# A hybrid encoder layer: the product with the values is issued between the two halves of a head's turned probabilities

## The chip, the cores and the metric

The kernel runs on one core of a Trainium2 chip. The metric is device time in microseconds, taken over whole executions: the median of the runs. One further execution was recorded by the hardware profiler, and every time below that is not called a median comes from that recording, counted from the start of its span.

The engines are called TensorE (PE in the rows, its weight loads PEld), VectorE (DVE), ScalarE (ACT), GpSimd (POOL) and SyncE (SP). Each works through its own queue in order, and they meet through semaphores.

## The reference

One encoder layer is applied with the same weights to a prompt of 1024 tokens and a sample of 256. After a modulated norm and a projection, four parts follow: grouped-query attention (8 heads of 64, 2 key/value heads, so 4 query heads to each), a convolution of width 31 beside it, an output projection, and 16 experts of which each picks its tokens. The change lies in the attention alone:

```python
sc = jnp.einsum('bqkgd,bskd->bkgqs', qblk, k).astype(jnp.float32) * scale
p = jax.nn.softmax(sc, axis=-1)
return jnp.einsum('bkgqs,bskd->bqkgd', p.astype(v.dtype), v)
```

Everything is in fp32.

## The kernel before

Every engine has one hand-written program, and the order of the work is the order in which the lines stand there. Before the attention lie the modulation and the projection of queries, keys, values and convolution input; behind it the output projection, the routing and the experts, which take most of the time.

The attention runs over 20 steps (the list `steps`). A step is 128 query rows of one key/value head and has `QPK` = 4 query heads. The first 16 steps belong to the prompt (two key/value heads, 8 tiles of rows each; 8 key tiles of 128), the last 4 to the sample (2 key tiles). A head is numbered n = 4 s + h over all steps. This is its way through the engines:

- TensorE computes its scores (`scores`, L1204; on the prompt four matmuls of 512 columns) into one of two pairs of banks, by the parity of h.
- VectorE takes the negative maximum of each row (`maximum`, L1700).
- ScalarE takes the exponential with the row's sum (`exponent`, L799), into `probs`, again one of two by parity. That it is done is counted in `probs_ready`.
- TensorE turns the probabilities (`turn_probs`, L1214) in two halves of 4 transposes (1 for the sample): half 0 into bank 4, half 1 into bank 5. All heads share these two banks. A half waits in `turn_bank_free` until the copy of the same half of the head before is done.
- ScalarE copies the halves into `probs_t` (`probs_out`, L808) and counts them in `turn_bank_free`.
- For two heads together TensorE multiplies the turned probabilities with the values (`weigh(s, pair)`, L1227; 32 small matmuls on the prompt, 8 on the sample). Pair 0 (heads 0 and 1) is issued at h = 2 of its own step, pair 1 (heads 2 and 3) at h = 0 of the next. It waits for the copies of both heads.
- The inverses of the sums are taken on VectorE (`invert`, L1720), turned on TensorE (`turn_inv`, L1233), copied by ScalarE (`inv_t_out`, L815), spread over rows by TensorE (`spread_inv`, L1239), copied again (`inv_rows_out`, L821) and multiplied into the result on VectorE (`mix`, L1727).

The scores run two heads ahead: `scores(n + 2)` is issued after the turning of head n, since the exponential of head n must have read that pair of banks.

ScalarE's order in a step decides much. It takes the exponential of the next head first, and then copies the head whose turning is under way:

```python
exponent(n + h + 1, h + 1, nt)
...
if s and h == 1:
    inv_t_out(s - 1)
if s and h == 3:
    inv_rows_out(s - 1)
probs_out(n + h, h, nt)
```

VectorE has the taps of the convolution's last span to do beside the attention (L1602): 6 a step, 2 behind each of three maxima. Behind step 7 ScalarE runs a pass over two finished spans of the convolution (`silu_span`, L774), with a load of another activation table ahead and one behind. In the sample's steps it and VectorE also split the output weights in two parts (L827, L1706) and finish the last span.

SyncE and GpSimd have nothing to do in the attention but wait for its end.

Of the kernel before, what the change touches and what calls it, by code (L numbers as in the profile page):

```python
# [33 lines left out]
P = 128  # L34
# [47 lines left out]
def encoder_layer(nc, x_p, x_s, c_p, c_s, ada_w, ada_b, norm_mix, w_in, q_norm, k_norm, conv_w, conv_b,  # L82
# [13 lines left out]
    def put(name, shape, dt, offset):  # L96
        return nc.alloc_sbuf_tensor_at(name, shape, dt, offset=offset)

    def keep(name, shape, dt=F32):
        n = int(np.prod(shape[1:])) * 4  # L100
        t = put(name, shape, dt, at["small"])
        at["small"] += (n + 31) // 32 * 32
        assert at["small"] <= Z1
        return t

    ident = keep("ident", [P, P])
# [54 lines left out]
    ada2 = [put(f"ada2_{k}", [P, 4 * ADA_BLOCK], F32, ada2_at[k]) for k in range(KC)]  # L161
    c_at = (Z3, Z3 + 4096, Z3 + 10240)
    c_t = [put(f"c_t{i}", [P, CC, n], F32, c_at[i]) for i, (_, n) in enumerate(SPANS)]

    w_out_sb = put("w_out_sb", [P, KC, D], F32, Z1)
    probs = put("probs", [P, 2, SP_TOK], F32, Z1 + 32768)
# [19 lines left out]
    s_hi = put("s_hi", [P, 2, KC, P], F32R, Z2 + 73728)  # L186
    mix_lo = put("mix_lo", [P, CC, TOK], F32R, Z1 + 57344)
    c_lo = [put(f"c_lo{i}", [P, CC, n], F32R, c_at[i]) for i, (_, n) in enumerate(SPANS)]
    logits_t = put("logits_t", [NE, TOK], F32, Z2 + 81920)

# [47 lines left out]
    with ExitStack() as ctx:  # L238
# [3 lines left out]
        def bank(k):  # L242
            return two[k // 2][:, k % 2, :]

        def sem(name):
            return ctx.enter_context(nc.semaphore(name))
# [55 lines left out]
        turned = sem("turned")  # L302
        turn_bank_free = sem("turn_bank_free")
# [135 lines left out]
        HEADS_ALL = STEPS * QPK  # L439
# [571 lines left out]
        def _(pe):  # L1011
# [4 lines left out]
            for c in range(CC):  # L1016
                last = pe.transpose(bank(0)[:, 128 + TAPS * c:128 + TAPS * (c + 1)], taps_row[:, P * c:P * (c + 1)],
                                    ident[0:TAPS, 0:TAPS])
# [117 lines left out]
            def mean(s):  # L1136
                for c in range(CC):
                    pe.wait_ge(conv_done[s], CC * (TAPS - 1) + c + 1)
                    for b, c0, c1 in STAT_BANK[s]:
                        last = pe.matmul(bank(b)[:, 0:c1 - c0], ones[:, :], c_t[s][:, c, c0:c1], start=(c == 0), stop=(c == CC - 1))  # L1140
                last.then_inc(mean_ready, 1)

            def variance(s):
                pe.wait_ge(squared, CC * (s + 1))
                for c in range(CC):
                    for b, c0, c1 in STAT_BANK[s]:
                        last = pe.matmul(bank(b)[:, 0:c1 - c0], ones[:, :], sq_c[s][:, c, c0:c1], start=(c == 0), stop=(c == CC - 1))
                last.then_inc(var_ready, 1)

            def mod_row(out, row, bias_row, c, n):  # L1150

                m = out.shape[0]
                pe.matmul(out, ident[:, row:row + 1].to_broadcast([P, m]), mod_rows[:, c:c + n], start=True, stop=False)
                for i in range(n // 256):
                    last = pe.matmul(out[:, 256 * i:256 * (i + 1)], ident[0:8, bias_row + i:bias_row + i + 1].to_broadcast([8, m]),
                                     bias_rows[:, :], start=False, stop=(i == n // 256 - 1))
                return last
# [36 lines left out]
            def scores(n):  # L1194

                j, t, t0, nk, _ = steps[n // QPK]
                h = n % QPK
                if n >= 2:
                    pe.wait_ge(probs_ready, n - 1)
                k0 = P * t0  # L1200
                for c in range(0, P * nk, 512):
                    w = min(512, P * nk - c)
                    for part, ks in enumerate((k_hi, k_lo)):
                        last = pe.matmul(two[h % 2][:, c // 512, 0:w], q_st[:, t, j * QPK + h, :], ks[:, j, k0 + c:k0 + c + w],  # L1204
                                         start=(part == 0), stop=(part == 1))
                last.then_inc(scores_ready, 1)

            def turn_probs(n, h, nk):
                pe.wait_ge(probs_ready, n + 1)
                kk = nk // 2  # L1210
                for half in range(2):
                    pe.wait_ge(turn_bank_free, 2 * n + half + 1)
                    for k in range(kk):
                        last = pe.transpose(bank(4 + half)[:, P * k:P * (k + 1)],  # L1214
                                            probs[:, h % 2, P * (kk * half + k):P * (kk * half + k + 1)], ident[:, :])
                    last.then_inc(turned, 1)

            def weigh(s, pair):

                j, t, t0, nk, _ = steps[s]  # L1220
                pe.wait_ge(turn_bank_free, 2 * (s * QPK + 2 * pair + 1) + 4)
                if s >= 2 and pair == 0:
                    pe.wait_ge(mixed, s - 1)
                o = P * pair
                for k in range(nk):
                    for i in range(2):
                        last = pe.matmul(bank(6 + s % 2)[HD * i:HD * (i + 1), o:o + P], v_rows[:, t0 + k, j, :], probs_t[:, k, 2 * pair + i, :],  # L1227
                                         start=(k == 0), stop=(k == nk - 1))
                last.then_inc(weighed, 1)

            def turn_inv(s):
                pe.wait_ge(sums_inverted, s + 1)
                pe.transpose(bank(6 + s % 2)[0:QPK, 256:256 + P], inv[:, s % 2, :], ident[:, :]).then_inc(inv_turned, 1)  # L1233

            def spread_inv(s):
                pe.wait_ge(inv_t_copied, s + 1)
                for h in range(QPK):
                    i, c = h % 2, h // 2
                    last = pe.matmul(bank(6 + s % 2)[HD * i:HD * (i + 1), 256 + P * c:256 + P * (c + 1)], ident[0:QPK, h:h + 1].to_broadcast([QPK, HD]),  # L1239
                                     inv_t[:, :], start=True, stop=True)  # L1240
                last.then_inc(inv_spread, 1)
# [4 lines left out]
            for s, (j, t, t0, nt, l) in enumerate(steps):  # L1246
                n = s * QPK
                for h in range(QPK):
                    turn_probs(n + h, h, nt)
                    if s and h == 2:  # L1250
                        spread_inv(s - 1)
                    if n + h + 2 < HEADS_ALL:
                        scores(n + h + 2)
                    if s and h == 0:
                        weigh(s - 1, 1)
                        turn_inv(s - 1)
                    if h == 2:
                        weigh(s, 0)
                if t0 and j == 0 and l == 0:
                    pe.wait_ge(probs_ready, s * QPK)  # L1260
                    mean(2)
                if t0 and j == 1 and l == 0:
                    variance(2)
# [70 lines left out]
            for i in range(HT):  # L1334
                last = pe.transpose(bank(4)[0:RANKED, P * i:P * (i + 1)], aff_h[:, i, :, :].rearrange("p h e -> p (h e)"), ident[:, :])
# [10 lines left out]
            for t in range(SP_TOK // P, NT):  # L1346
                o = 256 + P * (t - SP_TOK // P)
                last = pe.transpose(bank(7)[0:NE, o:o + P], aff_r[:, t - SP_TOK // P, :], ident[:, :])
# [5 lines left out]
            for j in range(4):  # L1354
                last = mod_row(bank(1)[STRIP * j:STRIP * (j + 1), 0:256], STRIP * (2 + j // 2) + 1, 4 + j, 256 * (j % 2), 256)
# [4 lines left out]
            for i in range(2):  # L1360
                last = pe.transpose(bank(0)[:, 2 * RANKED + NE * i:2 * RANKED + NE * (i + 1)],
                                    top_s4[:, i, :, :].rearrange("e j q -> e (j q)"), ident[0:NE, 0:NE])
# [668 lines left out]
```

## Time and profile before

| | us |
|---|---|
| median of 3 runs | 1592.1 (1590.85 to 1600.15) |
| the profiled execution | 1591.72 |
| its span, first to last instruction | 1589.9 |
| attention, from the first scores to the last spread of inverses | 355.7 to 603 |
| TensorE busy in the span | 1473.2 |
| VectorE busy | 1120.5 |
| ScalarE busy | 794.4 |
| mean granted clock of TensorE | 0.961 of full |

Busy time is the time in which an engine's rows cover the clock; matmuls are pipelined and overlap in the rows, and their ends are modelled. A row of a timeline merges like instructions that follow each other; the brackets at its end give the idle time of its engine just before it and what ended it. A row of the chain of waits is a piece of the path that sets the end, so its time is without overlap. PEclk is TensorE's granted clock as a share of full speed. A row by stretch begins with the stretch and its length, and then has each engine's busy time in it with the count of instructions in brackets. The stretch from 367.60 to 452.00 lies in the prompt's steps 0 to 7, the one from 557.00 to 603.00 holds the sample's steps.

### The profile page before, as it was taken

The numbers are of one execution on the slowest core, as the hardware profiler recorded it, in microseconds if no ns is written. First come the engines' busy times: TensorE is split into PE (matmuls) and PEld (weight loads), VectorE is DVE, ScalarE is ACT, GpSimd is POOL, SyncE is SP. The second block draws the span as 40 slices with busy tenths as digits, with TensorE's granted clock in tenths as the row PEclk, the third lists the DMA queues.
The fourth block names the chain that finished last, engine by engine and source line by source line (L and its number), as shares of the span: only waits on it lengthen the run. The fifth ranks groups of instructions, "written<-read, shape, count | busy, mean of one in ns | idle before, by whom it ended". The sixth has DMA issues, their size and how long they took to land.

```text
span 1589.9 us, 27119 instructions
## 1 busy us (share of the span) xinstructions
PE 1473.2 (93%) x10051; PEld 1083.7 (68%) x10051; DVE 1120.5 (70%) x1594; ACT 794.4 (50%) x1306; POOL 177.9 (11%) x207
## 2 busy tenths in 40 slices
PE   3999999799989988997679999999999999999996
PEld 0777787447878856775257777777777777777774
DVE  0258898897868855436858777878777877777874
ACT  1222232127777764222346656666656666656662
POOL 0022112200000001111010111120111110111110
PEclk9999999899999979999589999999999999999998
DMA  8400001362000001321948898988898988898961
GB/s 318 152 19 27 27 1 54 120 263 94 2 1 1 2 1 66 120 93 67 370 142 265 287 306 283 308 270 286 285 305 290 305 271 287 283 306 288 304 193 17
DMA packets 110562, 281.31 MB, mean 177 GB/s; under 512 B 10533, under 2 KB 12681, under 8 KB 107432
## 3 DMA queue, kind: packets, MB, share of 16 engines
q1 hardware_dynamic: 102824, 259.53, 45.8%
q0 software_dynamic: 7680, 20.98, 5.8%
q8 instruction: 39, 0.64, 0.2%
q14 instruction: 19, 0.16, 0.0%
HBM read 259.51 MB, written 20.97 MB: 176 GB/s over the span
## 4 chain that ended last, share of the span: by engine, by line
PE 81%; DVE 7%; ACT 6%; issue 2%; SPq 1%; POOL 1%; DMA 1%; ACTq 0%; DVEq 0%; POOLq 0%
PE banks L1402 11%; PE banks L1377 10%; PE banks L1382 10%; PE banks L1378 10%; PE banks L1076 9%; PE banks L1087 6%; PE banks L1279 6%; PE banks L1214 4%; PE banks L1204 4%; PE banks L1227 4%; ACT xs_t L950 2%; DVE c_t L1602 2%; PE banks L1302 1%; PE banks L1409 1%; PE banks L1435 1%
## 5 line engine op out<-in xcount | busy, mean ns | idle before, releaser
L1912 DVE TENSOR_TENSOR low<-raw,high 128x1024 fp32r<-128x1024 f32 x384 | 447.9, 1219 | 1.0
L929 ACT ACTIVATE high<-raw 128x1024 fp32r<-128x1024 f32 x384 | 380.4, 1051 | 2.9 <-PEq L1350 2.2
L1602 DVE SCALAR_TENSOR_TENSOR c_t<-a_t,taps,c_t 128x256 f32<-128x256 f32 (+2 forms) x360 | 215.2, 662 | 0.5
L1377 PE MATMUL banks<-high,x_hi 128*128 128x512 f32 x512 | 208.3, 407 | 0.0
L1378 PE MATMUL banks<-high,x_lo 128*128 128x512 f32 x512 | 200.0, 391 | 0.0
L1382 PE MATMUL banks<-low,x_hi 128*128 128x512 f32 x512 | 158.4, 390 | 1.1 <-DVE low L1912 1.1
L1076 PE MATMUL banks<-h_t,w_in_sb 128*128 128x256 f32 x640 | 142.3, 379 | 1.2 <-DVE h_t L1552 1.2
L1076 PEld LDWEIGHTS banks<-h_t,w_in_sb 128*128 128x128 f32 x640 | 120.0, 190 | 16.9 <-issue 1.4
L1700 DVE TENSOR_REDUCE negmax<-banks 128x1 f32<-128x1024 f32 (+1 forms) x80 | 85.0, 1063 | 59.2 <-PE banks L1204 59.2
L1377 PEld LDWEIGHTS banks<-high,x_hi 128*128 128x128 f32 x512 | 96.0, 188 | 32.8 <-issue 13.6
L1402 PE MATMUL banks<-raw,xs_t 128*32 128x256 f32 x2048 | 117.8, 382 | 0.0
L1382 PEld LDWEIGHTS banks<-low,x_hi 128*128 128x128 f32 x512 | 96.0, 188 | 22.5 <-DVE low L1912 1.5
L799 ACT ACTIVATE probs<-banks,negmax 128x1024 f32<-128x1024 f32 (+1 forms) x80 | 79.3, 991 | 60.0 <-DVE negmax L1700 60.0
L1378 PEld LDWEIGHTS banks<-high,x_lo 128*128 128x128 f32 x512 | 96.3, 188 | 17.4
L1377 PE MATMUL banks<-high,hid_hi 128*128 128x512 f32 x256 | 104.2, 407 | 0.0
L1087 PE MATMUL banks<-w_in_sb,h_t 128*128 128x512 f32 (+1 forms) x320 | 104.0, 486 | 0.0
L1378 PE MATMUL banks<-high,hid_lo 128*128 128x512 f32 x256 | 100.0, 391 | 0.0
L1402 PEld LDWEIGHTS banks<-raw,xs_t 128*32 128x32 f32 x2048 | 63.4, 110 | 50.3 <-issue 11.9
L1214 PE MATMUL banks<-ident,probs 128*128 128x128 f32 x544 | 76.9, 282 | 16.0 <-ACT probs_t L808 14.2
L1937 DVE TENSOR_TENSOR hid<-hid,banks 128x512 f32<-128x512 f32 x32 | 22.0, 688 | 96.4 <-ACT hid L937 96.4
L1087 PEld LDWEIGHTS banks<-w_in_sb,h_t 128*128 128x128 f32 x320 | 60.5, 190 | 42.2 <-issue 38.3
L1214 PEld LDWEIGHTS banks<-ident,probs 128*128 128x128 f32 x544 | 63.4, 144 | 26.5 <-ACT probs L799 17.1
(216 smaller groups left out, 2186.9 us busy)
## 6 DMA issues: line engine op xcount, KB each, us to landing
raw<-in_w_gate SPq DMA_DIRECT2D x128, 512.0 KB, 4.5
raw<-in_w_up SPq DMA_DIRECT2D x128, 512.0 KB, 5.9
raw<-in_w_down SPq DMA_DIRECT2D x64, 1024.0 KB, 5.0
ada<-in_ada_w SPq DMA_DIRECT2D x24, 1024.0 KB, 8.5
w_in_sb<-in_w_in SPq DMA_DIRECT2D x1, 4096.0 KB, 20.8
x_in<-in_x_prompt SPq DMA_DIRECT2D x4, 1024.0 KB, 4.8
w_out_sb<-in_w_out SPq DMA_DIRECT2D x1, 4096.0 KB, 12.8
x_again<-in_x_prompt SPq DMA_DIRECT2D x4, 1024.0 KB, 5.6
```

The source lines that it names most:

```text
L929: act.activation(high[c % RING][:, :], raw[ph][:, k, :], ACT.Copy).then_inc(hi_ready, 1)
L1076: last = pe.matmul(bank(2 + n % 2)[:, 256 * part:256 * part + 256], w_in_sb[:, k, col:col + P], h_t[:, (p + 1) % 2, k, :], start=(k == 0), ...
L1087: last = pe.matmul(bank(b)[:, 0:n], h_t[:, (p + 1) % 2, k, P * a:P * (a + 1)], w_in_sb[:, k, c0:c0 + n], start=(k == 0), stop=(k == KC - 1))
L1214: last = pe.transpose(bank(4 + half)[:, P * k:P * (k + 1)], probs[:, h % 2, P * (kk * half + k):P * (kk * half + k + 1)], ident[:, :])
L1279: last = pe.matmul(two[q % 2][:, half, :], s, w[:, k, 512 * half:512 * half + 512], start=(k == 0 and i == 0), stop=(k == KC - 1 and i == 2))
L1377: pe.matmul(bank(b + h), s_hi_k, w_high[:, half], start=(k == 0), stop=False)
L1378: pe.matmul(bank(b + h), s_lo_k, w_high[:, half], start=False, stop=False)
L1382: last = pe.matmul(bank(b + h), s_hi_k, w_low[:, half], start=False, stop=(k == KC - 1))
L1402: last = pe.matmul(bank(6)[STRIP * j:STRIP * (j + 1), o:o + 256], s, raw[ph][:, k, 256 * j:256 * j + 256], start=(k == 0), stop=(k == KC - 1))
L1602: dve.scalar_tensor_tensor(out=c_t[s][:, c, :], in0=a_t[:, c, bass.ds(k + o, n)], scalar=taps[:, c, bass.ds(k, 1)], in1=c_t[s][:, c, :], o ...
L1700: dve.tensor_reduce(negmax[:, h:h + 1], two[h % 2][:, :, :].rearrange("p b n -> p (b n)")[:, 0:P * nk], AX.X, ALU.max, negate=True).then_i ...
L1912: dve.tensor_tensor(low[ph][:, k, :], raw[ph][:, k, :], high[c % RING][:, :].bitcast(F32), ALU.subtract).then_inc(lo_ready, 1)
```

## The change

The turning of a head is cut into its halves, as two calls. At h = 0 the product of the step before (heads 2 and 3) and the turn of its inverses are issued between the two halves, and at h = 2 the product of this step's heads 0 and 1. The spread of the inverses and the next scores come behind the second half. Before, both halves came first, then the spread, then the scores, and the product last. No instruction is added or removed, and the other engines' programs are as they were.

```diff
@@ -1205,15 +1205,14 @@
                                          start=(part == 0), stop=(part == 1))
                 last.then_inc(scores_ready, 1)
 
-            def turn_probs(n, h, nk):
+            def turn_probs(n, h, nk, half):
                 pe.wait_ge(probs_ready, n + 1)
                 kk = nk // 2
-                for half in range(2):
-                    pe.wait_ge(turn_bank_free, 2 * n + half + 1)
-                    for k in range(kk):
-                        last = pe.transpose(bank(4 + half)[:, P * k:P * (k + 1)],
-                                            probs[:, h % 2, P * (kk * half + k):P * (kk * half + k + 1)], ident[:, :])
-                    last.then_inc(turned, 1)
+                pe.wait_ge(turn_bank_free, 2 * n + half + 1)
+                for k in range(kk):
+                    last = pe.transpose(bank(4 + half)[:, P * k:P * (k + 1)],
+                                        probs[:, h % 2, P * (kk * half + k):P * (kk * half + k + 1)], ident[:, :])
+                last.then_inc(turned, 1)
 
             def weigh(s, pair):
 
@@ -1246,16 +1245,17 @@
             for s, (j, t, t0, nt, l) in enumerate(steps):
                 n = s * QPK
                 for h in range(QPK):
-                    turn_probs(n + h, h, nt)
-                    if s and h == 2:
-                        spread_inv(s - 1)
-                    if n + h + 2 < HEADS_ALL:
-                        scores(n + h + 2)
+                    turn_probs(n + h, h, nt, 0)
                     if s and h == 0:
                         weigh(s - 1, 1)
                         turn_inv(s - 1)
                     if h == 2:
                         weigh(s, 0)
+                    turn_probs(n + h, h, nt, 1)
+                    if s and h == 2:
+                        spread_inv(s - 1)
+                    if n + h + 2 < HEADS_ALL:
+                        scores(n + h + 2)
                 if t0 and j == 0 and l == 0:
                     pe.wait_ge(probs_ready, s * QPK)
                     mean(2)
```

## Rows read from the trace of the kernel before

**Rows 1.** The page: busy time of each engine; the chain that ended last, by engine.

```profile
PE 1473.2 (93%) x10051; PEld 1083.7 (68%) x10051; DVE 1120.5 (70%) x1594; ACT 794.4 (50%) x1306; POOL 177.9 (11%) x207
...
PE 81%; DVE 7%; ACT 6%; issue 2%; SPq 1%; POOL 1%; DMA 1%; ACTq 0%; DVEq 0%; POOLq 0%
```

**Rows 2.** By stretch: us, busy PE, PEld, DVE, ACT, POOL; PEclk, DMA share, GB/s.

```profile
367.60:452.00 84.40, 84.40 (x841) 70.21 (x839) 69.28 (x84) 62.34 (x126) 0.00 (x0) 1.00 0.01 1
557.00:603.00 46.00, 36.28 (x249) 24.52 (x245) 22.17 (x43) 29.75 (x92) 0.16 (x1) 0.81 0.00 1
```

**Rows 3.** Chain that ended last (start us, us, what): two products with the values.

```profile
372.21 1.90 PE banks L1227 x32
...
445.02 1.90 PE banks L1227 x32
```

**Rows 4.** Timeline (start us, us, instructions): TensorE in step 7.

```profile
444.95 1.97 PE L1227 MATMUL banks<-probs_t,v_rows 128*64 128x128 f32 x32
...
446.84 0.27 PE L1233 MATMUL banks<-ident,inv 128*4 128x128 f32 x1
...
446.95 1.04 PE L1214 MATMUL banks<-ident,probs 128*128 128x128 f32 x8
...
449.71 0.65 PE L1239 MATMUL banks<-inv_t,ident 4*64 4x128 f32 x8
...
451.09 0.40 PE L1204 MATMUL banks<-k_lo,q_st 128*128 128x512 f32 x1
...
451.41 1.97 PE L1227 MATMUL banks<-probs_t,v_rows 128*64 128x128 f32 x32
```

**Rows 5.** Timeline of step 0: scores, exponential, copy and turning.

```profile
361.04 0.40 PE L1204 MATMUL banks<-k_lo,q_st 128*128 128x512 f32 x1
...
362.74 1.11 ACT L799 ACTIVATE probs<-banks,negmax 128x1024 f32<-128x1024 f32 x1 [1.26 <-DVE negmax L1700]
362.84 0.40 PE L1204 MATMUL banks<-k_lo,q_st 128*128 128x512 f32 x1
...
363.84 1.07 ACT L808 ACTIVATE probs_t<-banks 128x512 f32<-128x512 f32 x2
...
364.57 1.06 PE L1214 MATMUL banks<-ident,probs 128*128 128x128 f32 x8 [1.34 <-ACT probs_t L808]
```

**Rows 6.** Timeline of step 7: ScalarE's small copies, and the next turning.

```profile
447.67 0.25 ACT L815 ACTIVATE inv_t<-banks 4x128 f32<-4x128 f32 x1
...
447.83 1.05 ACT L808 ACTIVATE probs_t<-banks 128x512 f32<-128x512 f32 x2
...
454.03 0.38 ACT L821 ACTIVATE inv_rows<-banks 128x256 f32<-128x256 f32 x1
...
454.29 1.08 ACT L808 ACTIVATE probs_t<-banks 128x512 f32<-128x512 f32 x2
...
454.71 0.40 PE L1204 MATMUL banks<-k_hi,q_st 128*128 128x512 f32 x1
...
454.94 0.39 PE L1204 MATMUL banks<-k_lo,q_st 128*128 128x512 f32 x1
455.01 0.96 PEld L1214 LDWEIGHTS banks<-ident,probs 128*128 128x128 f32 x8
```

**Rows 7.** Timeline of step 8, behind ScalarE's convolution pass.

```profile
464.31 1.94 PE L1214 MATMUL banks<-ident,probs 128*128 128x128 f32 x8 [5.08 <-ACT probs_t L808]
...
469.47 0.65 PE L1239 MATMUL banks<-inv_t,ident 4*64 4x128 f32 x8
```

**Rows 8.** Chain that ended last: a product of the sample, twice.

```profile
563.80 0.59 PE banks L1227 x8
...
576.53 1.05 PE banks L1227 x8
```

**Rows 9.** By stretch of 4 us, columns as in rows 2: steps 0 and 8.

```profile
360.00:364.00 4.00, 3.24 (x21) 2.49 (x19) 2.52 (x3) 2.73 (x7) 0.00 (x0) 1.00 1.02 416
...
464.00:468.00 4.00, 3.69 (x14) 3.23 (x15) 0.01 (x1) 2.88 (x7) 0.00 (x0) 0.50 0.00 2
```

## The prediction

> **What bounds the kernel now.** The engine table and the chain of waits come first. TensorE is busy for 93% of the span and carries most of the chain [rows 1]. These are averages, so the stretches come next. In 84.40 us of attention on the prompt TensorE is busy for all 84.40 us, VectorE for 69.28 and ScalarE for 62.34, and the granted clock is 1.00. In the last stretch, on the sample, TensorE is busy for only 36.28 of 46.00 us [rows 2]. So the change falls in a stretch where TensorE sets the pace, with no hole to fill and none to spare.
>
> The chain of waits gives the pace. The product with the values for heads 2 and 3 (`weigh(s - 1, 1)`) starts at 372.21 and, six steps later, at 445.02: 72.81 / 6 = 12.13 us a step [rows 3]. One such product is 1.90 us, and a step has two.
>
> The timeline shows what makes this work. I write S(n) for the scores of head n, T(n) for the turning of its probabilities (halves a and b), W for the product. Between S(n+2) and T(n+2), which needs it, other TensorE work must cover a path through two engines: VectorE's maximum, ScalarE's exponential with its sum, then, in ScalarE's fixed order, the copy of T(n+1) out of its bank, because T(n+2)a goes into that bank. In a steady step TensorE never idles: product, turn of the inverses, turning, spread and product follow each other [rows 4].
>
> Step 0 shows the path bare, since its heads 0 and 1 have no product behind their scores. The last matmul of S(2) ends at 361.04 + 0.40 = 361.44. The exponential behind the maximum starts at 362.74, the copy of T(1) behind it at 363.84, and T(2) at 364.57 [rows 5]. **The path is 364.57 - 361.44 = 3.13 us.** T(1) and S(3) stand beside it, and S(3) ends at 362.84 + 0.40 = 363.24, which is 1.80 us of cover. The row of T(2) has the difference as idle time: 1.34 us, released by ScalarE's copy. The order there is S, T, S, T with nothing else, and that matters below.
>
> **The change part by part.** It adds and removes no instruction; it moves two products a step on TensorE's queue, and no DMA, no other engine's queue and no tile. Only the neighbours differ.
>
> Before, the order in a step is T(0) S(2) W' I | T(1) S(3) | T(2) spread S(4) W | T(3) S(5), with I the turn of the inverses. After, it is T(0)a W' I T(0)b S(2) | T(1) S(3) | T(2)a W T(2)b spread S(4) | T(3) S(5).
>
> *Cover of heads 2 and 0.* Between S(2) and T(2) stood W', I, T(1) and S(3); now T(1) and S(3) alone, so 1.80 us. Between S(4) and the next step's T(0) stood W, T(3) and S(5); now 1.80 us again. Both are the order of step 0. The odd heads keep enough: S(3) is followed by T(2)a, W, T(2)b, spread and S(4), over 4 us.
>
> *The path in a steady step* is longer than in step 0, because ScalarE makes a small copy between the exponential and the copy out of the bank. For T(2) it is the inverses' copy (447.67), and the bank's copy follows 0.16 us later (447.83); for the next T(0) the copy of the spread rows (454.03), 0.26 us ahead of the bank's (454.29) [rows 6]. So 3.29 and 3.39 us. A steady step confirms the second: S(4) ends at 451.09 + 0.40 = 451.49, T's weights load at 455.01: 3.52 us, of which about 0.15 is a maximum that waited for a tap on VectorE. That load begins 0.07 us behind the last matmul of S(5) (454.94), with 0.16 to spare before that matmul's slot of 0.23 us (454.71 to 454.94) is over. So today's cover is just enough, and what is taken from it shows at once.
>
> *New idle time.* T(2): 3.29 - 1.80 = 1.49 us. Step 0 has it already, and in step 8 ScalarE's long convolution pass (below) holds TensorE back until that head's maximum is long done; that leaves 14 of steps 1 to 15: 20.9 us. T(0) of the next step: after step 0, which makes no small copy, 1.34 us; after steps 1 to 14, 3.39 - 1.80 = 1.59 us, times 14: 22.3 us; after step 15 the next head has 256 columns, and between nothing and 1.59 us I take 0.7. **Sum 45.2 us.**
>
> *Beside the moved product.* W waits for the copy of the second half of the head before, one copy (about 0.54 us) behind the one T(2)a waits for; T(2)a takes 0.44 us (S is four slots of 0.23, so T is 1.80 - 0.92 = 0.88) and W is slow to begin behind another shape (from 451.09 to 451.41, where a score's matmul is followed in 0.23), so nothing is left to wait for. The two new changes of shape cost between nothing and 0.2 us a product, 31 times: I take 0.07, 2.2 us. T(0)b waits for a bank long free by then. Behind T(0)b on TensorE stands S(2), which VectorE's maximum waits for, and that is counted. ScalarE's copy of T(0)b is now held until the product has passed, and the exponential of head 2 queues behind it; but that exponential needs S(2), 0.92 us after T(0)b, and its maximum, so the copy is done first. VectorE gets 3.1 us more a step for the same 10 us of work.
>
> *ScalarE's convolution pass.* It holds T(5) back by 5.08 us [rows 7]. It starts behind the copy of T(3), and from there to T(5) nothing changes: no gain, no loss.
>
> *The sample's four steps.* One large and seven small products move; a small one is 0.59 us on the chain at full clock and 1.05 at half [rows 8]. With each newly on the path: 1.90 + 7 x 1.05 = 9 us more. Some lie on the path today and could leave it: up to 6 us less. Other engines' work sets most of this stretch, so I take 1 us more.
>
> Together 45.2 + 2.2 + 1 = 48 us. The profiled execution took 1591.72 us (span 1589.9 and 1.8 around it), the median of the runs is 1592.1. So 1591.7 + 48 = **1640 us**, 3% slower.
>
> **The rivals.**
>
> *TensorE's row hides slack (not slower by over 1%).* Ends of matmuls are modelled. Weight loads fill only 70.21 of the 84.40 us [rows 2]; the rest, 14.2 us over 6.96 steps, is 2.04 us a step. If that were waiting in disguise, the new 3.1 us a step would first eat it, and 1.0 would show: 15 x 1.0 = 15 us, 1607 us, and nothing at all from 3.1 us of slack on. Against it: eight matmuls of one shape take 0.59 us at full and 1.05 at half clock [rows 8], so the array's rate sets them, not a wait; and step 0's 1.34 us stood open. The Trainium skill ("Perfetto Trace Analysis", Identifying the Most-Contended Engine) says that matmul occupancy is no good measure of TensorE's headroom and takes the share of the weight loads; by that rule this rival would hold.
>
> *The clock falls at the new gaps.* After 5.08 us of idle time the granted clock is 0.50 of full, its lower level of 1.2 GHz [rows 7, 9], and T(1), S(3), T(2) take from 464.31 to the spread at 469.47, 5.16 us [rows 7]; in a steady step they take from 446.95 to 449.71, 2.76 us [rows 4]. So a fall costs 2.4 us. With one at each of the 30 new gaps: 72 us more, 1712 us. Against it: around the idle 1.34 us of step 0 the clock stays at 1.00, with TensorE busy for 3.24 of 4.00 us [rows 9], about the share the new step would have (12.1 of 15.3). The Trainium skill ("TensorE: Matmul & The Clock Gate", A second HAM failure mode: psum-queue depth-cycling) tells of a kernel in which frequent short idles between groups of matmuls, as it cycled through banks, made the clock swing; by that rule this rival would come.
>
> *The new waits are filled.* If the moved product closed more idle time in the sample's 46 us than I allow (9.7 us are idle there) while the prompt steps lost nothing, the kernel would be up to 1% faster: 1582. It needs the path of 3.13 us to shrink to 1.80, and the change touches no part of it.
>
> **How the numbers follow.** My forecast 0.87, the slack 0.05, the clock 0.05, filled waits 0.01, something else that slows 0.02. About 1% is what a measurement of this kernel can tell from no change, so faster 0.01, same 0.05, slower 0.94. Low end: no small copy on the path (30 gaps of 1.34 us at most, 39 us), no cost of shapes, 6 us gained on the sample: 1591.7 + 33 = 1625. High end: 45 + 6 for shapes, 4 for maxima that wait for taps as the one above, 9 on the sample: 64 us, 1656. That range leaves out the 1607 and the 1712, 1 in 10 together, and a little of my own.
>
> **What would show it.** In the changed profile T in prompt steps should have idle time ahead of it twice a step, about 1.5 us each and some 30 more times than now, released by ScalarE's copy out of the banks (or its exponential); the product's period should be about 15.3 us with the clock at 1.00; the sample's stretch should last 46 us within some. I am wrong if the period stays near 12.1, if a product in the middle has idle time of its own, or if the clock falls inside the prompt steps.

## The result and the profile after

The kernel became slower: 1652.4 us median of 4 runs (1647.07 to 1656.9) against 1591.6 of 4, a ratio of 1.0368 with a 95% interval of 1.0313 to 1.0422. The forecast was 1640 us, in a range of 1625 to 1656.

Executions of one and the same kernel differ here by some 10 us, and the recorded ones differ ahead of the attention, where nothing was changed (the first scores start between 354.97 and 356.93 in six of the nine below and between 363.31 and 364.00 in three), so stretches of the profiles say more than whole times. The table, which has the experiments below as well, cuts each profile at three rows: the first scores, the turning of the last prompt head (step 15, h = 3), and the first matmul of the output projection.

| us | to the first scores | prompt | sample | rest of the span |
|---|---|---|---|---|
| before | 355.66 | 201.54 | 48.71 | 983.99 |
| the change | 363.66 | 252.01 | 53.25 | 986.08 |
| first product alone | 354.97 | 227.07 | 50.60 | 983.66 |
| second product alone | 356.92 | 228.70 | 51.79 | 984.49 |
| next head | 364.00 | 235.22 | 55.74 | 986.74 |
| small copies last | 356.68 | 246.50 | 52.84 | 985.88 |
| sample only | 363.31 | 201.14 | 52.73 | 985.82 |
| copy first | 356.93 | 235.53 | 53.28 | 985.96 |
| maximum twice | 356.88 | 327.54 | 53.45 | 986.13 |

The change costs 252.01 - 201.54 = 50.5 us on the prompt and 4.5 on the sample, 55 us in all, against a forecast of 48. The 8.0 us ahead of it are not the change's: small copies last has the same order on TensorE and starts at 356.68. The rest is 2.1 us longer, which no term of the forecast covers; with it the time from the first scores on grew by 57.1 us, where the medians differ by 60.7. It is 1.8 to 2.8 us longer in every profile that has both products between halves in the sample's steps, and -0.3 and 0.5 us longer in the two that have one, so it seems to belong to the order there. About 1 us of it lies in the first 20 us of the output projection, where the granted clock is 0.86 in place of 0.92; the other half was not followed.

The page after, the rows of [rows 1]:

```profile
PE 1492.2 (90%) x10051; PEld 1089.0 (66%) x10051; DVE 1116.8 (67%) x1594; ACT 799.6 (48%) x1306; POOL 190.3 (11%) x207
...
PE 79%; ACT 7%; DVE 6%; issue 4%; SPq 1%; POOL 1%; DMA 1%; ACTq 0%; DVEq 0%; POOLq 0%
```

Two stretches of it, as in [rows 2], the first from the prompt's steps:

```profile
376.00:486.00 110.00, 88.72 (x857) 71.49 (x856) 69.35 (x84) 65.38 (x126) 0.00 (x0) 1.00 0.00 1
616.00:669.00 53.00, 37.09 (x243) 24.77 (x241) 25.13 (x49) 33.00 (x97) 0.16 (x1) 0.76 0.00 1
```

TensorE was busy for all of such a stretch; now it is idle for 21.28 of 110 us, at an unchanged clock of 1.00. The work is the same and holes have come in. The chain shows the period, between the products of heads 2 and 3 as in [rows 3]:

```profile
395.93 1.90 PE banks L1226 x32
...
473.88 1.90 PE banks L1226 x32
```

Five steps in 77.95 us: 15.59 us a step, where it was 12.13.

The timeline of one step after, with TensorE and ScalarE, has the holes and what ends them:

```profile
447.47 1.11 ACT L799 ACTIVATE probs<-banks,negmax 128x1024 f32<-128x1024 f32 x1 [1.60 <-DVE negmax L1700]
447.58 0.40 PE L1204 MATMUL banks<-k_lo,q_st 128*128 128x512 f32 x1
...
448.57 0.25 ACT L815 ACTIVATE inv_t<-banks 4x128 f32<-4x128 f32 x1
448.73 1.05 ACT L808 ACTIVATE probs_t<-banks 128x512 f32<-128x512 f32 x2
...
449.44 0.63 PE L1213 MATMUL banks<-ident,probs 128*128 128x128 f32 x4 [1.47 <-ACT probs_t L808]
450.00 1.73 PEld L1226 LDWEIGHTS banks<-probs_t,v_rows 128*64 128x64 f32 x32 [0.17 <-ACT probs_t L808]
450.00 1.97 PE L1226 MATMUL banks<-probs_t,v_rows 128*64 128x128 f32 x32
...
451.90 0.66 PE L1213 MATMUL banks<-ident,probs 128*128 128x128 f32 x4
452.48 0.41 PEld L1238 LDWEIGHTS banks<-inv_t,ident 4*64 4x64 f32 x8 [0.17 <-issue]
...
455.68 0.39 PE L1204 MATMUL banks<-k_lo,q_st 128*128 128x512 f32 x1
...
456.66 0.37 ACT L821 ACTIVATE inv_rows<-banks 128x256 f32<-128x256 f32 x1
456.93 1.08 ACT L808 ACTIVATE probs_t<-banks 128x512 f32<-128x512 f32 x2
...
457.67 0.63 PE L1213 MATMUL banks<-ident,probs 128*128 128x128 f32 x4 [1.60 <-ACT probs_t L808]
458.23 1.97 PE L1226 MATMUL banks<-probs_t,v_rows 128*64 128x128 f32 x32
```

Read it from the scores: the next head's scores end at 447.58 + 0.40 = 447.98, and TensorE has nothing to do until ScalarE has finished the exponential (447.47), the small copy (448.57) and the first half's copy (448.73). Then the turning of head 2 begins, after 1.47 us of idle time. At 457.67 the same happens ahead of head 0, with the other small copy on the way, 1.60 us. These are step 0's shape [rows 5] and the copies of [rows 6], now in every step.

The waits of TensorE from 375 on, after (to 600) and before (to 557); columns: total us, times, longest:

```profile
PE banks L1213 <- ACT probs_t L808: 46.5, 28, 5.2
```

```profile
PE banks L1214 <- ACT probs_t L808: 5.1, 1, 5.1
```

The one wait of before is that behind ScalarE's convolution pass [rows 7]; it is still there. The other 27 are new: 46.5 - 5.2 = 41.3 us, 1.53 us each.

### The profile page after: what moved, and what is told of

Its sections match the earlier page's. It is cut to its first block, busy times and chain, and to the rows that moved or that the text cites. A ratio compares the mean times of both kernels' runs of the same rounds, so it can differ in the third digit from the quotient of the medians.

```text
span 1655.0 us, 27199 instructions
## 1 busy us (share of the span) xinstructions
PE 1492.2 (90%) x10051; PEld 1089.0 (66%) x10051; DVE 1116.8 (67%) x1594; ACT 799.6 (48%) x1306; POOL 190.3 (11%) x207
## 4 chain that ended last, share of the span: by engine, by line
PE 79%; ACT 7%; DVE 6%; issue 4%; SPq 1%; POOL 1%; DMA 1%; ACTq 0%; DVEq 0%; POOLq 0%
PE banks L1402 10%; PE banks L1377 10%; PE banks L1382 9%; PE banks L1378 9%; PE banks L1076 9%; PE banks L1087 6%; PE banks L1279 5%; PE banks L1226 4%; PE banks L1213 3%; DVE negmax L1700 2%; PE banks L1204 2%; ACT xs_t L950 2%; PE banks L1302 1%; ACT probs_t L808 1%; PE banks L1029 1%
## 5 line engine op out<-in xcount | busy, mean ns | idle before, releaser
L1213 PE MATMUL banks<-ident,probs 128*128 128x128 f32 x544 | 84.6, 283 | 63.6 <-ACT probs_t L808 61.7
L1076 PEld LDWEIGHTS banks<-h_t,w_in_sb 128*128 128x128 f32 x640 | 122.1, 193 | 17.9 <-issue 1.6
L808 ACT ACTIVATE probs_t<-banks 128x512 f32<-128x512 f32 (+1 forms) x160 | 79.6, 526 | 26.3 <-PE banks L1213 26.2
```

The lines of the kernel that those rows point to most:

```text
L808: act.activation(probs_t[:, kk * half:kk * half + kk, h, :], bank(4 + half)[:, 0:kk * P].rearrange("p (k q) -> p k q", k=kk), ACT.Copy).th ...
L1076: last = pe.matmul(bank(2 + n % 2)[:, 256 * part:256 * part + 256], w_in_sb[:, k, col:col + P], h_t[:, (p + 1) % 2, k, :], start=(k == 0), ...
L1213: last = pe.transpose(bank(4 + half)[:, P * k:P * (k + 1)], probs[:, h % 2, P * (kk * half + k):P * (kk * half + k + 1)], ident[:, :])
```

## The experiments

I held two theories apart. The **path theory** is the prediction's: a product moved away from between two scores uncovers the way from scores to turning. The **cut theory**: the cutting itself costs, by changes of shape on TensorE and by copies of ScalarE that the product holds back. All runs but that of the sample's order tell the two apart, the first two by where the idle time stands. A ratio is against executions of the kernel before taken beside that experiment, with medians of 1598.6 us for the first four experiments and 1599.5 for the last three; the brackets hold its 95% interval.

**First product alone.** Only the product of heads 2 and 3 goes between the halves:

```diff
                     turn_probs(n + h, h, nt, 0)
                     if s and h == 0:
                         weigh(s - 1, 1)
                         turn_inv(s - 1)
-                    if h == 2:
-                        weigh(s, 0)
                     turn_probs(n + h, h, nt, 1)
...
                         scores(n + h + 2)
+                    if h == 2:
+                        weigh(s, 0)
```

> Only the product of heads 2 and 3 (with the turn of the inverses) goes between the halves, at h = 0; the product of heads 0 and 1 stays behind the scores. Path theory (a product that leaves the place between two scores uncovers the way maximum, exponential, copy): idle time of about 1.5 us ahead of the turning of head 2 alone, none ahead of head 0, plus 0.2 us for the cut: product period 12.13 + 1.7 = 13.8 us, 25 us more in the prompt steps, 2 in the sample's, 1619 us. Cut theory (the cost is the cut itself: changes of shape, and ScalarE's copies held back by the product): half of the 56 us, 1620 us, but spread over the product's neighbours, with no more idle time ahead of head 2 than ahead of head 0.

1620.2 us median, ratio 1.016 (1.0102 to 1.0218), 25.5 us more on the prompt. The timeline of a step:

```profile
454.21 0.60 PE L1213 MATMUL banks<-ident,probs 128*128 128x128 f32 x4
454.74 1.97 PE L1226 MATMUL banks<-probs_t,v_rows 128*64 128x128 f32 x32
...
458.10 1.03 PE L1213 MATMUL banks<-ident,probs 128*128 128x128 f32 x8
...
461.54 1.10 PE L1213 MATMUL banks<-ident,probs 128*128 128x128 f32 x8 [1.48 <-ACT probs_t L808]
```

The head whose turning is cut (454.21) has no idle time ahead of it. The idle time stands ahead of head 2 (461.54), whose turning is whole, but whose cover left. That speaks for the path and against the cut.

From the start of the cut turning to that of the next head this takes 458.10 - 454.21 = 3.89 us. Before, with the turning whole, it took 446.95 [rows 4] - 443.06 = 3.89:

```profile
443.06 1.04 PE L1214 MATMUL banks<-ident,probs 128*128 128x128 f32 x8
```

So this cut, with its changes of shape, costs nothing that shows.

In one earlier step the granted clock fell, about 2 us behind a gap of 1.48 us like the others, and the product took 3.06 us in place of 1.97:

```profile
432.29 1.10 PE L1213 MATMUL banks<-ident,probs 128*128 128x128 f32 x8 [1.48 <-ACT probs_t L808]
...
435.53 3.06 PE L1226 MATMUL banks<-probs_t,v_rows 128*64 128x128 f32 x32
```

```profile
434.00:436.00 2.00, 2.00 (x8) 1.20 (x10) 1.29 (x3) 1.55 (x4) 0.00 (x0) 0.60 0.00 0
```

With the scores ahead of the product that fall cost 1.6 us of the 25.5.

**Second product alone.** The other way round:

```diff
                     turn_probs(n + h, h, nt, 0)
-                    if s and h == 0:
-                        weigh(s - 1, 1)
-                        turn_inv(s - 1)
                     if h == 2:
                         weigh(s, 0)
...
                         scores(n + h + 2)
+                    if s and h == 0:
+                        weigh(s - 1, 1)
+                        turn_inv(s - 1)
```

> Only the product of heads 0 and 1 goes between the halves, at h = 2. Path theory: idle time of about 1.6 us ahead of the turning of the next step's head 0 alone, period 12.13 + 1.8 = 13.9 us, 27 us more in the prompt steps and 3 in the sample's, 1622 us; the two single moves add up to the whole. Cut theory: 1620 us, as for the other product.

1623.2 us, ratio 1.0169 (1.0116 to 1.0222), 27.2 us more on the prompt. The idle time has moved to head 0, which is whole here:

```profile
456.84 1.12 PE L1213 MATMUL banks<-ident,probs 128*128 128x128 f32 x8 [1.60 <-ACT probs_t L808]
```

25.5 + 27.2 = 52.7 us, or 51.1 without the fall of the clock in the first, and both together cost 50.5: the two moves add up to within 1 us.

**Next head.** Both products between halves again, as many cuts, but of heads 1 and 3:

```diff
-                    if s and h == 0:
+                    if s and h == 1:
                         weigh(s - 1, 1)
                         turn_inv(s - 1)
-                    if h == 2:
+                    if h == 3:
                         weigh(s, 0)
```

> Both products stand between halves, but of the next head: at h = 1 and h = 3 in place of h = 0 and h = 2. As many cuts, changes of shape and held copies as in the change. Path theory: heads 2 and 0 have their cover back (S, half, product, half, S), but the product now covers one head in place of two, so the odd heads lose: S(5) to T(5) has 1.80 us of cover against 3.13 (1.3 us idle ahead of head 1, no small copy there), S(3) to T(3) about 2.6 against 3.13 (0.5 idle ahead of head 3): period 12.13 + 1.8 + 0.4 = 14.3 us, 33 us more in the prompt steps, 3 in the sample's, 1628 us. Cut theory: as the change, 1652 us, period 15.6.

1634.0 us, ratio 1.0225 (1.018 to 1.027). The period is (476.99 - 390.63) / 6 = 14.39 us, where the path theory had 14.3 and the cut theory 15.6, and 33.7 us more on the prompt, where 33 were expected. The two turnings that wait are those of heads 1 and 3, by the times worked out ahead:

```profile
454.75 0.63 PE L1213 MATMUL banks<-ident,probs 128*128 128x128 f32 x4 [1.34 <-ACT probs_t L808]
...
461.96 0.63 PE L1213 MATMUL banks<-ident,probs 128*128 128x128 f32 x4 [0.55 <-ACT probs_t L808]
```

Heads 2 and 0 wait no longer. (The sample's stretch holds one fall of the clock, to 0.62 from 600 to 604, behind a gap of 1.25 us.) Before, a product stood between S(n+2) and T(n+1), and so lay beside the ways of two heads at once. Between two halves it lies beside one, and whichever head is chosen, the other loses.

**Small copies last.** The change, with ScalarE's small copies off the way:

```diff
+                    probs_out(n + h, h, nt)
                     if s and h == 1:
                         inv_t_out(s - 1)
                     if s and h == 3:
                         inv_rows_out(s - 1)
-                    probs_out(n + h, h, nt)
```

> The change, with ScalarE's small copies of the inverses and of the spread rows behind the copies of the turned halves, not ahead. Path theory: the gap ahead of head 2 falls by 0.16 us and that ahead of head 0 by 0.26, both to 1.34: period 15.60 - 0.42 = 15.2 us, 6 us less than the change, 1646 us. Cut theory: nothing, 1652 us, period 15.6.

1646.9 us, ratio 1.0311 (1.0256 to 1.0366): in whole times no more than a hint, but the period is (464.47 - 403.74) / 4 = 15.18 us, where 15.2 was expected, and the prompt 5.5 us shorter than the change's. Both gaps fell to step 0's:

```profile
455.89 0.63 PE L1213 MATMUL banks<-ident,probs 128*128 128x128 f32 x4 [1.34 <-ACT probs_t L808]
463.84 0.63 PE L1213 MATMUL banks<-ident,probs 128*128 128x128 f32 x4 [1.33 <-ACT probs_t L808]
```

**Copy first.** The change, with the copy of heads 1 and 3 ahead of the next exponential:

```diff
+                    if h % 2:
+                        probs_out(n + h, h, nt)
                     if h + 1 < QPK:
                         exponent(n + h + 1, h + 1, nt)
...
-                    probs_out(n + h, h, nt)
+                    if h % 2 == 0:
+                        probs_out(n + h, h, nt)
```

> The change, but at h = 1 and h = 3 ScalarE copies the turned halves of that head first and takes the next exponential and the small copy behind. Path theory: the way from scores to turning is then maximum, the rest of the copies, exponential: about 3.0 us in place of 3.29 and 3.39, and the product no longer waits for the second half's copy (0.1 us): idle time ahead of heads 2 and 0 of about 1.2 us, period 15.60 - 0.9 = 14.7 us, 14 us less than the change, 1638 us. Cut theory: nothing, 1652 us.

1633.4 us, ratio 1.0242 (1.0181 to 1.0303), period (466.71 - 394.22) / 5 = 14.50 us, 16.5 us less than the change on the prompt. One of the two gaps of a step, with the exponential ahead of it and the product behind:

```profile
457.82 0.39 PE L1207 MATMUL banks<-k_lo,q_st 128*128 128x512 f32 x1
457.91 1.12 ACT L799 ACTIVATE probs<-banks,negmax 128x1024 f32<-128x1024 f32 x1
...
459.17 0.66 PE L1216 MATMUL banks<-ident,probs 128*128 128x128 f32 x4 [0.97 <-ACT probs L799]
459.76 1.97 PE L1229 MATMUL banks<-probs_t,v_rows 128*64 128x128 f32 x32
```

The releaser is now the exponential, and the gap 0.97 us where I expected 1.2 (the other gap is 0.97 too). The product no longer waits for a copy, yet it begins 459.76 - 459.17 = 0.59 us behind the half, as in the change (450.00 - 449.44 = 0.56). So the 0.17 us that the change's profile puts down to a copy there cost nothing: without that wait the product begins no earlier.

**Sample only.** The order of the change under `if t0`, the old one on the prompt:

```diff
-                    if s and h == 0:
+                    if t0 and s and h == 0:
                         weigh(s - 1, 1)
                         turn_inv(s - 1)
-                    if h == 2:
+                    if t0 and h == 2:
                         weigh(s, 0)
...
                         scores(n + h + 2)
+                    if not t0 and s and h == 0:
+                        weigh(s - 1, 1)
+                        turn_inv(s - 1)
+                    if not t0 and h == 2:
+                        weigh(s, 0)
```

> The order of the change in the sample's four steps alone; the prompt steps as before. It asks where the 6.0 us come from that the stretch from step 15's first product to the output projection lost, where 1.7 were forecast. Path theory: the products stand on the way of the even heads there too, and the stretch is 4 to 6 us longer (56.6 us in place of 50.5 at most), 1597 us. Rival (the stretch is longer because the prompt steps left other engines at another place): nothing, 50.5 us, 1592 us.

Ratio 1.0008 (0.9977 to 1.0039): the whole time can't tell. The prompt is as before (201.14 us), the sample's stretch 4.0 us longer:

```profile
564.45:617.18 52.73, 37.49 (x246) 25.18 (x244) 24.33 (x48) 32.70 (x97) 0.16 (x1) 0.76 0.00 1
```

So, as far as one profile of each can tell, 4.0 of the 4.5 us come from the order in the sample's own steps. (The 6.0 us that the expectation names were taken from step 15's first product on, which stands earlier in the new order; cut at the turning behind it, as in the table, they are 4.5.)

**Maximum twice.** The change, with one step of the way made longer:

```diff
                 dve.wait_ge(scores_ready, n + 1)
+                if h % 2 == 0 and nk == SP_TOK // P:
+                    dve.tensor_reduce(spare[:, h:h + 1], two[h % 2][:, :, :].rearrange("p b n -> p (b n)")[:, 0:P * nk], AX.X, ALU.max, negate=True)
```

> The change, with VectorE's maximum of heads 0 and 2 taken twice in the prompt steps (the first into a spare tile). VectorE then has 12.9 us of work a step, under the period. Path theory: both gaps grow by the whole 1.22 us: 2.7 and 2.8 us idle, period 15.60 + 2.4 = 18.0 us, 37 us more than the change, 1689 us (more if the clock falls at gaps of this length). Cut theory: nothing, 1652 us.

1728.4 us (2 runs), ratio 1.0822 (1.0746 to 1.0897). The gaps grew nearly as expected, to 2.61 and 2.74 us; but the period is not 18.0: four steps, from 399.94 to 482.30, take 20.59 us each. What the clock does tells the steps apart. In one it stays up, 1.00 from 428 to 448, and the products take the usual 1.97 us:

```profile
431.30 0.63 PE L1214 MATMUL banks<-ident,probs 128*128 128x128 f32 x4 [2.61 <-ACT probs_t L809]
431.86 1.97 PE L1227 MATMUL banks<-probs_t,v_rows 128*64 128x128 f32 x32
...
440.65 0.63 PE L1214 MATMUL banks<-ident,probs 128*128 128x128 f32 x4 [2.74 <-ACT probs_t L809]
441.21 1.97 PE L1227 MATMUL banks<-probs_t,v_rows 128*64 128x128 f32 x32
```

The next gap of 2.61 us ends at 449.14, so this step lasts 449.14 - 431.30 = 17.84 us. In the step behind it the clock falls at both gaps; the second fence has three stretches of 4 us around the second one:

```profile
449.14 0.63 PE L1214 MATMUL banks<-ident,probs 128*128 128x128 f32 x4 [2.61 <-ACT probs_t L809]
449.70 3.44 PE L1227 MATMUL banks<-probs_t,v_rows 128*64 128x128 f32 x32
...
460.13 1.00 PE L1214 MATMUL banks<-ident,probs 128*128 128x128 f32 x4 [2.74 <-ACT probs_t L809]
461.06 3.21 PE L1227 MATMUL banks<-probs_t,v_rows 128*64 128x128 f32 x32
464.20 0.27 PE L1233 MATMUL banks<-ident,inv 128*4 128x128 f32 x1
```

```profile
456.00:460.00 4.00, 1.39 (x9) 0.87 (x7) 4.00 (x6) 1.98 (x5) 0.00 (x0) 1.00 0.00 0
460.00:464.00 4.00, 3.87 (x36) 3.57 (x36) 0.77 (x1) 2.16 (x4) 0.00 (x0) 0.57 0.00 0
464.00:468.00 4.00, 3.63 (x27) 2.72 (x23) 2.13 (x2) 0.60 (x1) 0.00 (x0) 1.00 0.00 2
```

Behind the second gap the granted clock is down, 0.57 over the stretch and so mostly at the lower level of 1.2 GHz, and the products behind both gaps take 3.44 and 3.21 us in place of 1.97. On the prompt 22 of the 30 gaps of 2.46 to 2.75 us have such a slow product behind them and 8 have not. The path theory gives 12.13 + 2.61 + 2.74 + 0.38 (what else two gaps cost, below) = 17.9 us, which is the step without a fall; the other 2.75 us of the mean period are the clock's. In those four steps six of eight gaps had a fall: 4 x 2.75 / 6 = 1.8 us a fall. The expectation had left room for this, but gave it no price. The cut theory had no change at all.

No version tried beats the kernel before: its prompt steps have TensorE busy throughout, so an order could at best give back the time behind ScalarE's convolution pass or time on the sample, and each of these orders made the sample's stretch longer.

## Why the prediction was right, and where it was off

**The path: right.** The gaps were worked out as 1.49 and 1.59 us from step 0's 3.13 us and the two small copies, and came as 1.47 to 1.48 and 1.60. They stand where they were said to stand, are ended by ScalarE's copy, and answered as they should when the small copies went off the way (small copies last), the copy and the exponential changed places (copy first) and the maximum was taken twice.

**What a gap costs: more than its idle time, and the term was left out.** The cover of 1.80 us was counted to the end of the last matmul of the scores, 0.40 us behind its start. But where nothing waits, the next turning starts 0.23 us behind that start, 455.17 - 454.94 [rows 6]:

```profile
455.17 1.04 PE L1214 MATMUL banks<-ident,probs 128*128 128x128 f32 x8
```

So the end of that matmul (as the profile models it) overlaps other work in a steady step, and at a gap it overlaps none. In the step shown above the turnings start 449.44 - 447.58 = 1.86 and 457.67 - 455.68 = 1.99 us behind the last matmul's start. Less 0.23 that is 1.63 and 1.76 us lost, 0.16 a gap beyond the idle time in the rows. The prediction had this slot of 0.23 us beside [rows 6], but did not take it into the sum. On the prompt 29 new gaps make 4.6 us of it.

**The count: right.** 30 were named. From 375 to 600 there are 27; behind that stretch lie two more of 1.60 and 1.47 us, and that of the first sample head, 0.86 us, where 0.7 was taken. Step 8 has none at head 2, as argued from ScalarE's pass.

**ScalarE's pass: right.** Its wait is 5.18 us, where it was 5.08 [rows 7].

**The change of shape: the lower bound was nearer.** I took 0.07 us a product between bounds of nothing and 0.2. The period grew by 15.59 - 12.13 = 3.46 us; without the 1.63 and 1.76 that the gaps cost, 0.07 are left for both products of a step. The single moves agree: the cut at h = 0 costs 3.89 - 3.89 = 0.00, and in the second product alone the cut at h = 2 takes 453.27 - 448.64 = 4.63 us from turning to turning, where it was 453.31 - 448.74 = 4.57. So the prompt, forecast at 46.6 us more, came to 50.5 by the tail at the gaps and not by the shapes. "Nothing is left to wait for" held, as copy first shows.

**The sample: mis-sized.** 1 us was taken between -6 and 9, and 4.5 came, 4.0 of them by the order there, with 2 us more behind it in the output projection and after. Which head's way sets it in which of the four steps I have not shown.

**The rivals.** The slack in TensorE's row is refuted: the whole of the new idle time, 1.48 + 1.60 = 3.08 us, is in the 3.46 us that the period grew by, and nothing of it was eaten. The Trainium skill ("Perfetto Trace Analysis", Identifying the Most-Contended Engine) judges TensorE's headroom by the share of weight loads, among others. That share was 83% before [rows 2], and the other 17% took up nothing of the new gaps.

In the change the clock did not fall at the gaps: it is 1.00 in the prompt's steps throughout, but for the stretch behind ScalarE's pass. But the rival was nearer than its chance of 0.05 said. It came behind one gap of 1.48 us in the first product alone, and behind 22 of 30 gaps in the maximum twice. The Trainium skill ("TensorE: Matmul & The Clock Gate", A second HAM failure mode: psum-queue depth-cycling) tells of a kernel whose clock swung at frequent short idles between groups of matmuls. The maximum twice agrees with that, and the change, with 30 gaps of 1.33 to 1.60 us on the prompt, does not. Longer gaps brought more falls, but TensorE's busy share was lower with them (111.65 of 152 us from 376 to 528, against 88.72 of 110), and which of the two decides is not shown. The new waits were not filled.

## What to carry to other kernels

On an engine that works through its queue in order, ask of every piece of work which waits it stands beside, not only which it waits for: a product between one head's scores and the turning of the head before lies beside two ways at once, and moved by a few instructions beside one. A step at the start of a loop, where the work in question does not exist yet, can show in the profile what a steady step will look like without it. And an engine that is busy throughout, as here, has no room for an order that uncovers a way it depends on: the whole new gap was lost, and 0.16 us with it, since the end of the last matmul ahead of a gap no longer lies beside other work.

## What was not expected of the hardware

Idle gaps of 1.48 and 1.60 us in 15.6 us left TensorE's granted clock at 1.00 on the prompt in the change, and one gap of 1.48 us in the first product alone had a fall behind it. Gaps of 2.46 to 2.75 us had one behind 22 of 30, and cost 1.8 us a fall in the four steps counted above. So a way that is made a little longer can cost more than as much again by the clock: one more maximum made a gap 1.1 us longer, and cost (20.59 - 15.59) / 2 = 2.5 on the mean.
